# How the gate values of eight sample tokens are scattered in a one-layer decoder step: from eight transfers of 128 partitions to 128 transfers of 8

## The chip, the cores and the metric

The kernel runs on one core of a Trainium2 chip. The metric is the device time of one execution in microseconds (us), lower is better. The core has five engines that matter here: TensorE (PE, matmuls), VectorE (DVE), ScalarE (ACT), GpSimd (POOL) and SyncE (SP, which here only starts transfers). They run their own instruction queues in order and meet on semaphores. "[waits x]" in a list of instructions means a wait on the semaphore x.

## The reference

One decoder layer is computed for 256 prompt tokens and 8 sample tokens (264 in all, model width 2048) that share all weights: an input projection, two attention-like branches and their merge, then a channel mixer called PEER, then a per-layer embedding. The change is in the mixer. For each token eight heads pick 16 experts each out of 128 x 128:

```python
def peer_route(h, w_q, sub_keys):
    q = (h @ w_q).reshape(T, PEER_HEADS, 2, PEER_DK)
    s = jnp.einsum('thpd,hpkd->thpk', q, sub_keys)
    sv, si = lax.top_k(s, PEER_TOPK)
    cand = (sv[:, :, 0, :, None] + sv[:, :, 1, None, :]).reshape(T, PEER_HEADS, PEER_TOPK * PEER_TOPK)
    cv, ci = lax.top_k(cand, PEER_TOPK)
    ia = jnp.take_along_axis(si[:, :, 0], ci // PEER_TOPK, axis=-1)
    ib = jnp.take_along_axis(si[:, :, 1], ci % PEER_TOPK, axis=-1)
    return ia * N_KEYS + ib, jax.nn.softmax(cv, axis=-1)

    # then, over the picked experts of a token:
    act = jax.nn.gelu(jnp.einsum('td,thkd->thk', hi, eu[ii]), approximate=False)
    y   = jnp.einsum('thk,thkd->td', act * gi, ev[ii])
```

## The kernel before

The tokens lie along the free dimension (264 columns), features along the 128 partitions. All fp32 weights stream in blocks of 128x2048 through a ring of four buffers. ScalarE writes a rounded copy of a quarter block (L431), VectorE the remainder (L436), and TensorE multiplies three combinations of the halves (L626 to L628). One block is called a unit.

The mixer does not gather weights. It multiplies all 16384 experts for all tokens, and applies a dense table of gates that is zero where an expert was not picked:

- The first expert loop (`dense("u", 32)`, L1083) has 128 units, each with the scores of 128 experts; ScalarE applies the gelu (L1339), and SyncE stores four units at a time into `acts` in device memory (L552).
- The second expert loop (`outputs`, L1085 to L1098, called at L1100) reads back `acts` and `gates` in groups of four units. GpSimd multiplies the two (L1462), ScalarE (L1355) and VectorE (L2057) split the product, and TensorE multiplies it with `peer_v`.

Between them stands `gates`, a table of 16384 x 264 values in device memory, cleared earlier. While the first loop runs, VectorE computes the picks in the function `routing`, woven between its split instructions by a generator that is advanced by a cost budget for each quarter (L2035 to L2048). It does so for three tiles, c = 0 (tokens 0 to 127, one on each partition), c = 1 (tokens 128 to 255) and c = 2 (8 heads x 8 sample tokens, one pair on each of 64 partitions). For each tile it writes gate values (`RES[c] + 2 * P`) and their linear places in `gates` (`LIN + c * P`, L2029 to L2032), and raises `lin_ready`.

GpSimd adds the values into `gates` by indirect transfers (`add_gates`, L1438 to L1440). One instruction takes one column, so one value from each partition, and the values of one transfer must go to different places:

- For c = 0 and 1 a column is one pick (head h, rank k) of 128 different tokens. There are 128 columns. Two heads can pick the same expert for a token, so behind the sixteen columns of a head GpSimd waits until they have landed (L1448).
- For c = 2 the 64 x 16 tables are first put into another shape. SyncE stores them into `sample_rows` in device memory (L574 to L577) and loads them back turned (L578 to L582), so that the 8 tokens x 16 ranks lie along the 128 partitions and the heads along 8 columns (`LINS`, `GTS`). Then eight transfers do, one for each head, each waiting for the landing of the one before (L1449 to L1453).

GpSimd's queue is in program order: all of c = 0, all of c = 1, c = 2, two loads for the embedding, then the products of the second loop. SyncE's `load_activations(0)` (L554 to L563), which starts the second loop, waits for every one of these transfers (L559).

## Time and profile before

| | |
|---|---|
| runs (three) | 2936.59, 2934.53, 2939.6 us; median 2936.59 |
| profiled execution | 2936.59 us, its span 2934.9 us |
| busy in the span | PE 2809.5 us (96%), DVE 1784.8 (61%), ACT 1229.0 (42%), POOL 593.5 (20%) |
| first expert loop on TensorE | from 1283.8 to 2026.4 us |
| scatter of the gates on GpSimd | 264 indirect transfers, first start 1423.1, last start 2032.9 us |
| second expert loop on TensorE | starts at 2052.9 us |

Times inside the program count from the start of the span. In the timeline a row gives start, duration, engine, line, operation and what it writes and reads; the bracket gives how long the engine sat idle ahead of it and what released it. For GpSimd the duration of a transfer's instruction is the time in which the engine writes its descriptors; the data land later. "issue" is idle time for which the trace shows no wait.

### The profile page before, as it was taken

Reading aid. Unit: us, or ns where it says so; the run is one execution under the profiler, and the core shown is the slowest. Engines: PE = TensorE matmul, PEld = TensorE weight load, DVE = VectorE, ACT = ScalarE, POOL = GpSimd, SP = SyncE. Lnnn points to the kernel's source line nnn. Section 1 sums busy time; section 2 is a strip of 40 time slices with the busy share of each in tenths; the row PEclk is TensorE's granted clock in tenths of the full one; section 3 lists DMA queues with packets and bytes.
Section 4 is the critical chain, followed back from the end, with each engine's and each line's share of the span. In section 5 each row is a group of like instructions: output and inputs, shape, how many; then the busy total and the mean of one; then the engine's idle time right before and its main releaser. Section 6 shows DMA issues by size and latency. Waiting matters only on the chain.

```text
span 2934.9 us, 57573 instructions
## 1 busy us (share of the span) xinstructions
PE 2809.5 (96%) x22051; PEld 2681.2 (91%) x22051; DVE 1784.8 (61%) x3445; ACT 1229.0 (42%) x2123; POOL 593.5 (20%) x457
## 2 busy tenths in 40 slices
PE   6999989989999998999999999996999999999989
PEld 5999957878877887999999999996999999999989
DVE  4467545655353245458886444443788888888854
ACT  4455432023332024444545444443444444444454
POOL 2100012000000000000477677773011111111000
PEclk8999969989999999999999999998999999999999
DMA  5455415545765466755677777776565666666533
GB/s 195 177 185 182 175 64 187 200 163 205 285 251 225 144 215 203 260 187 205 199 211 208 199 206 206 198 208 219 202 231 216 229 223 223 229 233 229 206 119 121
DMA packets 167186, 588.78 MB, mean 201 GB/s; under 512 B 53474, under 2 KB 86514, under 8 KB 114098
## 3 DMA queue, kind: packets, MB, share of 16 engines
q1 hardware_dynamic: 103234, 539.96, 52.1%
q0 software_dynamic: 45808, 26.10, 5.0%
q10 hardware_dynamic: 18048, 21.50, 2.1%
q8 instruction: 52, 0.85, 0.1%
q14 instruction: 44, 0.36, 0.0%
HBM read 543.36 MB, written 44.13 MB: 200 GB/s over the span
## 4 chain that ended last, share of the span: by engine, by line
PE 74%; POOL 14%; DMA 5%; issue 4%; DVE 3%; ACT 0%; SPq 0%; DVEq 0%; POOLq 0%; ACTq 0%
PE ps L626 20%; PE ps L627 19%; PE ps L628 19%; POOL gates L1439 14%; PE ps L1050 4%; DMA gates<-arena 4%; PE ps L860 2%; PE ps L946 1%; PE ps L702 1%; PE ps L686 1%; PE ps L621 1%; PE ps L847 1%; DVE arena L1479 1%; PE ps L983 1%; PE ps L678 1%
## 5 line engine op out<-in xcount | busy, mean ns | idle before, releaser
L436 DVE TENSOR_TENSOR split<-arena,split 128x512 fp32r<-128x512 f32 x1568 | 1140.2, 730 | 790.4 <-ACT split L431 780.0
L431 ACT ACTIVATE split<-arena 128x512 fp32r<-128x512 f32 x1568 | 987.3, 631 | 1259.7 <-PE ps L628 1259.3
L626 PE MATMUL ps<-split 128*128 128x264 f32 x4224 | 1216.9, 288 | 47.1 <-DVE split L436 41.6
L627 PE MATMUL ps<-split 128*128 128x264 f32 x4224 | 1207.0, 286 | 0.0
L628 PE MATMUL ps<-split 128*128 128x264 f32 x4224 | 1205.9, 285 | 0.0
L626 PEld LDWEIGHTS ps<-split 128*128 128x128 f32 x4224 | 806.0, 191 | 72.8 <-DVE split L436 35.6
L627 PEld LDWEIGHTS ps<-split 128*128 128x128 f32 x4224 | 806.7, 191 | 0.5
L628 PEld LDWEIGHTS ps<-split 128*128 128x128 f32 x4224 | 802.4, 190 | 0.0
L626 PE MATMUL ps<-rounded,split 128*128 128x264 f32 x2048 | 583.4, 285 | 26.5 <-DVE rounded L2057 26.5
L627 PE MATMUL ps<-rounded,split 128*128 128x264 f32 x2048 | 583.7, 285 | 0.0
L628 PE MATMUL ps<-rounded,split 128*128 128x264 f32 x2048 | 580.0, 283 | 0.0
L1439 POOL DMA_INDIRECT gates<-arena x264 | 436.1, 1652 | 421.4 <-DVE arena L2032 246.1
L626 PEld LDWEIGHTS ps<-rounded,split 128*128 128x128 f32 x2048 | 386.3, 189 | 26.7 <-issue 26.7
L627 PEld LDWEIGHTS ps<-rounded,split 128*128 128x128 f32 x2048 | 386.2, 189 | 0.0
L628 PEld LDWEIGHTS ps<-rounded,split 128*128 128x128 f32 x2048 | 385.7, 188 | 0.0
L2069 DVE TENSOR_TENSOR arena<-arena,ps 128x264 f32<-128x264 f32 x512 | 216.8, 423 | 0.0
L1462 POOL TENSOR_TENSOR arena<-arena 128x1056 f32<-128x1056 f32 x32 | 78.8, 2464 | 646.7 <-DMA arena<-gates 646.7
L1050 PE MATMUL ps<-arena 128*128 128x264 f32 x512 | 117.0, 391 | 0.7 <-DVE arena L1879 0.7
L1050 PEld LDWEIGHTS ps<-arena 128*128 128x128 f32 x512 | 98.4, 193 | 18.9 <-issue 0.8
L462 POOL DMA_DIRECT2D arena<-in_vx x32 | 16.9, 528 | 273.6 <-PE ps L946 240.3
L1387 POOL MEMSET early<- 128x3088 f32 x1 | 2.7, 2671 | 274.9 <-PE ps L628 274.9
L1307 ACT ACTIVATE split<-arena 128x264 f32 x16 | 6.8, 423 | 122.8 <-DVE arena L1899 122.8
(314 smaller groups left out, 1591.0 us busy)
## 6 DMA issues: line engine op xcount, KB each, us to landing
arena<-in_wd SPq DMA_DIRECT2D x280, 1024.0 KB, 5.6
arena<-in_vd SPq DMA_DIRECT2D x128, 1024.0 KB, 4.8
arena<-in_kx SPq DMA_DIRECT2D x64, 512.0 KB, 4.6
gates<-arena ACTq DMA_DIRECT2D x32, 528.0 KB, 3.2
acts<-arena SPq DMA_DIRECT2D x32, 528.0 KB
arena<-acts SPq DMA_DIRECT2D x32, 528.0 KB, 5.8
arena<-gates SPq DMA_DIRECT2D x32, 528.0 KB, 6.8
arena<-in_vx SPq DMA_DIRECT2D x32, 512.0 KB, 6.7
```

The source lines that it names most:

```text
L431: nc.scalar.activation(ckh(q), at(WR + (s % 4) * D_MODEL + q * QW, QW), ACT.Copy).then_inc(hi_ready, 1)
L436: nc.vector.tensor_tensor(ckl(q), at(WR + (s % 4) * D_MODEL + q * QW, QW), as_f32(ckh(q)), ALU.subtract).then_inc(lo_ready, 1)
L621: last = mm(bank(n)[:, 0:T], ones, blk(SQ, k), start=(k == 0), stop=(k == KT - 1))
L626: mm(out, wh, xh, start=start, stop=False)
L627: mm(out, wh, xl, start=False, stop=False)
L628: return mm(out, wl, xh, start=False, stop=stop)
L678: last = mm(bank(n)[0:count, 0:T], cst(C_SEL + 15 - b, count), at(base + (b % 4) * T, T), start=(b == 0), stop=(b == count - 1))
L860: last = mm(bank(n)[:, i * P:(i + 1) * P], at(lhs + o, P), at(rhs + o, P), start=True, stop=True)
L1050: last = mm(ps[:, n % 4 + 4 * half, 0:T], wr(j)[:, (half * NH + k) * P:(half * NH + k + 1) * P], ot3[:, half * NH + k, :], start=(k == 0), ...
L1439: pool.indirect_dma_start(gate_rows, bass.IndirectOffsetOnAxis(at(places, 1).bitcast(U32), 0), at(values, 1), None, compute_op=ALU.add).th ...
L1462: nc.gpsimd.tensor_tensor(a, a, at(WBUF + b * GRP, GRP), ALU.mult).then_inc(prod_ready, 1)
L2069: V.tensor_tensor(xt3[:, d, :], xt3[:, d, :], ps[:, 4 + q, 0:T], ALU.add).then_inc(y_added, 1)
```

## The change

The shape of the sample tables is now changed on chip and to another layout: 8 tokens on 8 partitions, 128 picks (8 heads x 16 ranks) along 128 columns, as for the other two tiles. VectorE spreads each of the three 64 x 16 tables (first index, second index, gate) into a 64 x 128 table that is zero outside its own head (`LX`), TensorE multiplies a 64 x 8 selector of the token (`ROW_T`) with it in three matmuls that stand in the first expert loop after 56 units (`TURN`), which cuts that loop in two, and VectorE copies the sum out of PSUM (`RT2`) and computes the places from it. SyncE's four small transfers and the internal tensor `sample_rows` are gone. GpSimd treats c = 2 like the other tiles, with 8 instead of 128 partitions: 128 transfers, and a landing wait behind each sixteen.

```diff
--- before.py
+++ after.py
@@ -100,7 +100,7 @@
 
 
 
-EXPS = (19, 43, 51)
+EXPS, TURN = (19, 43, 51), 56
 
 ROUTE_TILES = ((P, NH), (P, NH), (NH * NS, 1))
 
@@ -140,9 +140,7 @@
                 row = 32 * (2 * half + parity) + g
                 c[row, C_OWNH + g] = 1
                 c[row, C_FOLD + 4 * half + g] = 1
-
-    c[:, C_TOK:C_TOK + 2] = i + P * np.arange(2)[None, :]
-    c[:, C_TOK + 2] = SEQ + np.arange(P) % NS
+    c[:, C_TOK:C_TOK + 3] = i + P * np.arange(3)[None, :]
     c[:, C_EPS] = EPS
     c[:, C_EPS128] = P * EPS
     return c
@@ -258,13 +256,10 @@
         gates = nc.dram_tensor("gates", (N_KEYS, P, T), F32, kind="Internal").ap()
         acts = nc.dram_tensor("acts", (N_KEYS // EG, P, EG * T), F32, kind="Internal").ap()
         gate_rows = gates.rearrange("a b (t o) -> (a b t) o", o=1)
-
-        sample_rows = nc.dram_tensor("sample_rows", (2, NH * NS, 16), F32, kind="Internal").ap()
         GRP = EG * T
         ACTR = BIG
-        LINS = BIG + 4 * GRP
-        GTS = LINS + NH
-        LIN = GTS + NH
+        RT2 = BIG + 4 * GRP
+        LIN = RT2 + 384
         LT = LIN + 384
         ABUF = LT + P
         WBUF = ABUF + 2 * GRP
@@ -287,8 +282,10 @@
         CFA = CSB + 128
         CFB = CFA + 128
         RSM = CFB + 128
-        RES = (RSM + 32, CST + C_CAUS, small_base)
+        LX = RSM + 32
+        RES = (LX + 384, CST + C_CAUS, small_base)
         assert RES[0] + 384 <= NF
+        ROW_H, ROW_T = RSM + 8, RSM + 16
 
         GPL = BIG
         WPL = HRAW + KT * T
@@ -360,10 +357,10 @@
         bcx_ready, og_ready = sem("bcx_ready"), sem("og_ready")
         dg_ready, sp_in, sp_exp, sp_ready, of_ready = (sem(n) for n in ("dg_ready", "sp_in", "sp_exp", "sp_ready", "of_ready"))
         mt_ready, x1_ready, x2_ready = sem("mt_ready"), sem("x1_ready"), sem("x2_ready")
-        re_in, re_exp = sem("re_in"), sem("re_exp")
+        re_in, re_exp, res_ready = sem("re_in"), sem("re_exp"), sem("res_ready")
         qz_ready, sel_step = sem("qz_ready"), sem("sel_step")
         oha_ready, ohb_ready = sem("oha_ready"), sem("ohb_ready")
-        rows_out, rows_back, al_ready = sem("rows_out"), sem("rows_back"), sem("al_ready")
+        turned, rows_read, al_ready = sem("turned"), sem("rows_read"), sem("al_ready")
         zero_tile, gates_zero, lin_ready, gates_added = sem("zero_tile"), sem("gates_zero"), sem("lin_ready"), sem("gates_added")
         act_stored, prod_ready = sem("act_stored"), sem("prod_ready")
         aw_loaded = [sem(f"aw_loaded{b}") for b in range(2)]
@@ -556,7 +553,7 @@
                 if g >= 2:
                     sp.wait_ge(al_ready, g - 1)
                 else:
-                    sp.wait_ge(gates_added, 16 * (2 * P + NH))
+                    sp.wait_ge(gates_added, 16 * 3 * P)
                 sp.wait_ge(act_stored, 16 * (g + 1))
                 w = gates[4 * g:4 * g + 4].rearrange("a b t -> b a t")
                 sp.dma_start(at(ABUF + g % 2 * GRP, GRP), acts[g]).then_inc(aw_loaded[g % 2], 16)
@@ -571,15 +568,6 @@
                     load_w(0, 0, s, *((wd, 136 + 4 * (g + 1) + j) if g < 31 else (vd, j)))
                 if g:
                     store_activations(g - 1)
-                if g == 15:
-                    sp.wait_ge(lin_ready, 3)
-                    sp.dma_start(sample_rows[0], at(LIN + 2 * P, 16, NH * NS)).then_inc(rows_out, 16)
-                    sp.dma_start(sample_rows[1], at(RES[2] + 2 * P, 16, NH * NS)).then_inc(rows_out, 16)
-                if g == 16:
-                    sp.wait_ge(rows_out, 32)
-                    for i, dst in enumerate((LINS, GTS)):
-                        sp.dma_start(at(dst, NH), sample_rows[i].rearrange("(h t) k -> (t k) h", t=NS),
-                                     allow_slow_non_contiguous=True).then_inc(rows_back, 16)
             load_activations(0)
             load_activations(1)
             store_activations(31)
@@ -1080,7 +1068,16 @@
 
             for c in range(3):
                 key_scores(c)
-            dense("u", 32)
+            with pe.Fori(0, TURN // 4) as it:
+                for j in range(RING):
+                    split_unit(it, 4, S0["u"] + j, JOB["u"] + j)
+            pe.wait_ge(res_ready, 1)
+            for i in range(3):
+                last = mm(ps[0:NS, 6, i * P:(i + 1) * P], at(ROW_T, NS, 64), at(LX + i * P, P, 64), start=True, stop=True)
+            last.then_inc(turned, 1)
+            with pe.Fori(TURN // 4, 32) as it:
+                for j in range(RING):
+                    split_unit(it, 4, S0["u"] + j, JOB["u"] + j)
 
             def outputs(it, b):
 
@@ -1097,6 +1094,7 @@
                                             j == 0, j == EG - 1)
                         last.then_inc(quarter_done, 1)
 
+            pe.wait_ge(rows_read, 1)
             with pe.Fori(0, 16) as it:
                 for b in range(2):
                     outputs(it, b)
@@ -1434,23 +1432,16 @@
 
 
             pool.wait_ge(gates_zero, 16 * N_KEYS // EG)
-
-            def add_gates(places, values):
-                pool.indirect_dma_start(gate_rows, bass.IndirectOffsetOnAxis(at(places, 1).bitcast(U32), 0),
-                                        at(values, 1), None, compute_op=ALU.add).then_inc(gates_added, 16)
-
-            for c in range(2):
+            for c in range(3):
                 pool.wait_ge(lin_ready, c + 1)
+                m = P if c < 2 else NS
+                source = RES[c] + 2 * P if c < 2 else RT2 + 2 * P
                 for h in range(NH):
-                    for e in range(16 * h, 16 * h + 16):
-                        add_gates(LIN + c * P + e, RES[c] + 2 * P + e)
-                    if c == 0 or h < NH - 1:
-                        pool.wait_ge(gates_added, 16 * (P * c + 16 * h + 16))
-            pool.wait_ge(rows_back, 32)
-            for h in range(NH):
-                if h:
-                    pool.wait_ge(gates_added, 16 * (2 * P + h))
-                add_gates(LINS + h, GTS + h)
+                    for k in range(16):
+                        e = 16 * h + k
+                        pool.indirect_dma_start(gate_rows, bass.IndirectOffsetOnAxis(at(LIN + c * P + e, 1, m).bitcast(U32), 0),
+                                                at(source + e, 1, m), None, compute_op=ALU.add).then_inc(gates_added, 16)
+                    pool.wait_ge(gates_added, 16 * (P * c + 16 * h + 16))
 
             pool.dma_start(at(WPL, PLE_KT * D_MODEL), wple).then_inc(ple_in, 16)
             pool.dma_start(at(PTI, PLE_KT * T), pT).then_inc(ple_in, 16)
@@ -2024,12 +2015,31 @@
                     ch(V.reciprocal(v(RSM, heads), v(RSM, heads)))
                     ins = V.tensor_tensor(gt, gt, v(RSM, heads).unsqueeze(2).broadcast_to([m, heads, 16]), ALU.mult)
                     yield 1.0
-                    ch(ins)
-
-                    row = v(LT, ex)
-                    ch(V.tensor_scalar(row, v(RE, ex), float(P * T), cst(C_TOK + c, 1, m), ALU.mult, ALU.add))
-                    ch(V.scalar_tensor_tensor(out=row, in0=v(RE + P, ex), scalar=float(T), in1=row, op0=ALU.mult, op1=ALU.add))
-                    V.tensor_copy(v(LIN + c * P, ex).bitcast(U32), row).then_inc(lin_ready, 1)
+                    if c == 2:
+                        ch(ins)
+                        V.tensor_reduce(v(ROW_T, NS), cst(C_ID, m, m).rearrange("p (h t) -> p t h", t=NS), AX.X, ALU.add)
+                        ch(V.tensor_reduce(v(ROW_H, NH), cst(C_ID, m, m).rearrange("p (h t) -> p h t", t=NS), AX.X, ALU.add))
+                        yield 0.6
+                        for i in range(3):
+                            ins = V.tensor_tensor(v(LX + i * P, P).rearrange("p (h k) -> p h k", k=16),
+                                                  v(RE + i * P, 16).unsqueeze(1).broadcast_to([m, NH, 16]),
+                                                  v(ROW_H, NH).unsqueeze(2).broadcast_to([m, NH, 16]), ALU.mult)
+                        ins.then_inc(res_ready, 1)
+                        assert unit[0] < TURN, unit
+                        while unit[0] <= TURN:
+                            yield 0.3
+                        dve.wait_ge(turned, 1)
+                        V.tensor_copy(at(RT2, 384, NS), ps[0:NS, 6, 0:384]).then_inc(rows_read, 1)
+                        dve.wait_ge(rows_read, 1)
+                        yield 0.6
+                    else:
+                        ch(ins)
+
+                    m2, firsts = (m, RE) if c < 2 else (NS, RT2)
+                    row = at(LT, P, m2)
+                    ch(V.tensor_scalar(row, at(firsts, P, m2), float(P * T), cst(C_TOK + c, 1, m2), ALU.mult, ALU.add))
+                    ch(V.scalar_tensor_tensor(out=row, in0=at(firsts + P, P, m2), scalar=float(T), in1=row, op0=ALU.mult, op1=ALU.add))
+                    V.tensor_copy(at(LIN + c * P, P, m2).bitcast(U32), row).then_inc(lin_ready, 1)
                     yield 0.9
 
             route = routing()
```

Three places show how the instructions move. First GpSimd's queue at the end of the scatter: the last columns of c = 1, the sample tokens, and the load of `in_wple` for the embedding. Before:

```order
L1439 DMA gates<-arena 4325376x1 [waits gates_added]
L1439 DMA gates<-arena 4325376x1 x15
L1439 DMA gates<-arena 4325376x1 [waits rows_back]
L1439 DMA gates<-arena 4325376x1 [waits gates_added] x7
L1455 DMA arena<-in_wple 128x4096
L1456 DMA arena<-in_pT 128x528
```

The row with `rows_back` is the first sample transfer, the two rows ahead of it are the last sixteen of c = 1. Now, again from the last sixteen of c = 1 on:

```order
L1442 DMA gates<-arena 4325376x1 [waits gates_added]
L1442 DMA gates<-arena 4325376x1 x15
L1442 DMA gates<-arena 4325376x1 [waits lin_ready,gates_added]
L1442 DMA gates<-arena 4325376x1 x15
L1442 DMA gates<-arena 4325376x1 [waits gates_added]
L1442 DMA gates<-arena 4325376x1 x15
```

The row with `lin_ready` begins c = 2. Where one row with `rows_back` and seven rows with `gates_added` stood, sixteen rows stand for each of eight heads, each sixteen with one wait, and the loads for the embedding follow behind them. The tensor names and forms read the same: the form does not tell the number of partitions, which is 128 before and 8 now for c = 2.

Second TensorE's queue between unit 55 and unit 56 of the first expert loop. Now:

```order
L614 MATMUL ps<-split 128x264
L615 MATMUL ps<-split 128x264
L616 MATMUL ps<-split 128x264
L1071 REGISTER_ALU
L1071 COMPARE_AND_BRANCH
L1076 MATMUL ps<-arena 8x128 [waits res_ready]
L1076 MATMUL ps<-arena 8x128 x2
L1078 UNCONDITIONAL_BRANCH
L1078 ISA
L409 ISA [waits evac0]
L614 MATMUL ps<-split 128x264 [waits lo_ready]
```

Before, no instruction stood there, and the loop ran on to its end, where the second expert loop follows:

```order
L626 MATMUL ps<-split 128x264
L627 MATMUL ps<-split 128x264
L628 MATMUL ps<-split 128x264
L646 REGISTER_ALU
L646 COMPARE_AND_BRANCH
L1100 UNCONDITIONAL_BRANCH
L1100 ISA
L1091 ISA [waits al_ready]
```

The new matmuls wait on `res_ready` from VectorE; the rest of the loop stands behind them.

Third SyncE's queue in the middle of the first expert loop, where it loads weights (`in_wd`) and stores activations (`acts`). Before:

```order
L552 DMA acts<-arena 128x1056 [waits evac3]
L576 DMA sample_rows<-arena 64x16 [waits lin_ready]
L577 DMA sample_rows<-arena 64x16
L486 DMA arena<-in_wd 128x2048 [waits lo_ready] x4
L552 DMA acts<-arena 128x1056 [waits evac3]
L581 DMA arena<-sample_rows 128x8x1 [waits rows_out]
L581 DMA arena<-sample_rows 128x8x1
```

Now:

```order
L549 DMA acts<-arena 128x1056 [waits evac3]
L483 DMA arena<-in_wd 128x2048 [waits lo_ready] x4
L549 DMA acts<-arena 128x1056 [waits evac3]
L483 DMA arena<-in_wd 128x2048 [waits lo_ready] x4
L549 DMA acts<-arena 128x1056 [waits evac3]
```

The two stores that waited on `lin_ready` and the two loads that waited on `rows_out` are gone from between the weight loads, and nothing else has changed its place.

## Rows read from the trace of the kernel before

**Rows 1.** The page: busy time of each engine, then the chain that ended last.
```profile
PE 2809.5 (96%) x22051; PEld 2681.2 (91%) x22051; DVE 1784.8 (61%) x3445; ACT 1229.0 (42%) x2123; POOL 593.5 (20%) x457
...
PE 74%; POOL 14%; DMA 5%; issue 4%; DVE 3%; ACT 0%; SPq 0%; DVEq 0%; POOLq 0%; ACTq 0%
PE ps L626 20%; PE ps L627 19%; PE ps L628 19%; POOL gates L1439 14%; PE ps L1050 4%; DMA gates<-arena 4%; PE ps L860 2%; PE ps L946 1%; PE ps L702 1%; PE ps L686 1%; PE ps L621 1%; PE ps L847 1%; DVE arena L1479 1%; PE ps L983 1%; PE ps L678 1%
```

**Rows 2.** Who waited for whom: us in total, times, longest us.
```profile
POOL gates L1439 <- issue: 89.1, 241, 6.6
POOL gates L1439 <- DMA gates<-arena: 86.1, 22, 6.3
...
PE ps L626 <- DVE rounded L2057: 26.5, 1, 26.5
```

**Rows 3.** Timeline, 2026 to 2056: start, duration (us), instruction [idle before <-releaser].
```profile
2026.14 0.28 PE L628 MATMUL ps<-split 128*128 128x264 f32 x1
...
2032.93 1.55 POOL L1439 DMA_INDIRECT gates<-arena  x1 [1.65 <-DMA gates<-arena]
...
2036.04 0.33 SPq L562 DMA_DIRECT2D arena<-acts  x1
...
2046.00 2.41 POOL L1462 TENSOR_TENSOR arena<-arena 128x1056 f32<-128x1056 f32 x1 [10.32 <-DMA arena<-gates]
...
2049.64 3.02 DVE L2057 TENSOR_TENSOR rounded<-arena,rounded 128x1056 fp32r<-128x1056 f32 x1 [21.83 <-ACT rounded L1355]
...
2052.89 0.58 PE L626 MATMUL ps<-rounded,split 128*128 128x264 f32 x1 [26.47 <-DVE rounded L2057]
```

**Rows 4.** Timeline of GpSimd: start and middle of the scatter, then its end.
```profile
1423.14 2.04 POOL L1439 DMA_INDIRECT gates<-arena  x1 [246.15 <-DVE arena L2032]
...
1458.84 2.00 POOL L1439 DMA_INDIRECT gates<-arena  x1 [3.80 <-DMA gates<-arena]
...
1989.75 1.79 POOL L1439 DMA_INDIRECT gates<-arena  x1 [0.30 <-issue]
1991.84 1.55 POOL L1439 DMA_INDIRECT gates<-arena  x1 [0.30 <-issue]
1998.41 1.83 POOL L1439 DMA_INDIRECT gates<-arena  x1 [5.02 <-DMA gates<-arena]
```

**Rows 5.** GpSimd's groups of instructions: busy us, mean ns | idle before, releasers.
```profile
L1439 POOL DMA_INDIRECT gates<-arena x264 | 436.1, 1652 | 421.4 <-DVE arena L2032 246.1 <-issue 89.1 <-DMA gates<-arena 86.1
...
L1385 POOL DMA_DIRECT2D early<-in_lx x64 | 31.1, 486 | 26.6 <-issue 26.6
L462 POOL DMA_DIRECT2D arena<-in_vx x32 | 16.9, 528 | 273.6 <-PE ps L946 240.3 <-issue 33.3
...
L1393 POOL DMA_DIRECT2D o_lf<-arena x1 | 1.0, 1046 | 0.0
```

**Rows 6.** Timeline of SyncE around the bounce of the sample rows.
```profile
1651.69 0.53 SPq L576 DMA_DIRECT2D sample_rows<-arena  x1
...
1674.89 2.58 SPq L581 DMA_DIRECT2D arena<-sample_rows  x2
```

**Rows 7.** Line L2032, then stretches: us, busy of each engine, PEclk, DMA, GB/s.
```profile
L2032 DVE CAST arena<-arena x3: 167/229/230, 1422.0 to 1596.5; 128x128 uint32<-128x128 f32 x2, 64x16 uint32<-64x16 f32 x1
...
1500.00:1600.00 100.00, 100.00 (x830) 100.00 (x829) 79.80 (x190) 53.65 (x92) 76.19 (x45) 1.00 0.74 201
1600.00:1700.00 100.00, 100.00 (x829) 100.00 (x829) 47.84 (x70) 48.37 (x86) 69.49 (x44) 1.00 0.74 203
2053.00:2060.00 7.00, 7.00 (x39) 7.00 (x40) 1.95 (x4) 1.38 (x3) 0.00 (x0) 0.64 0.01 2
```

**Rows 8.** The chain of waits, 1270 to 1285: start us, us, what.
```profile
1271.75 1.05 issue
1272.80 7.38 PE ps L1077 x64
...
1283.82 0.32 PE ps L626
```

## The prediction

> **What bounds the kernel now.** I read the page first. TensorE is busy 96% of the span, and the chain that ended last is 74% TensorE, but 14% of it is a single GpSimd line, L1439, which writes the gate values into device memory by indirect transfers [rows 1]. So there is one stage in which the end is set by GpSimd's queue and not by the matmuls. The reader should see in [rows 1] that 14% of 2934.9 us is about 411 us, which is more than a short handover.
>
> The waits say where it comes to light [rows 2]: TensorE has one idle stretch of 26.5 us put down to DVE L2057, and L1439 waits 22 times for landings of its own transfers (86.1 us in all), and has 241 short gaps called "issue", 89.1 us together. The stretch itself [rows 3] shows what the 26.5 us are: the first expert loop (128 units that multiply by `peer_u`) ends at 2026.4 (2052.89 less 26.47). The last L1439 is issued at 2032.93, and SyncE may read the gates back at 2036.04. The read, the product on GpSimd, the split on ScalarE and VectorE follow, and TensorE starts the second loop at 2052.89. So from the release of SyncE to the matmul there are 16.9 us, and everything after (second loop, norm, embedding) hangs on it. The last 10 us of GpSimd's scatter are already exposed. Any later landing moves the end one for one, and TensorE's slack there is zero.
>
> GpSimd's stage has a simple rhythm [rows 4]: one instruction about every 1.9 us, sixteen of them, then a gap of some 4 us in which it waits for their landing. The first one starts when the first index table is there, after 246 us without work. There are 128 instructions for tokens 0 to 127, 128 for tokens 128 to 255, and 8 for the eight sample tokens. The first 256 run from 1423.14 to 1991.54 (1989.75 + 1.79), 568.4 us. The eight sample ones have a landing wait between each two and take 1991.84 to 2036.0, 44.2 us. By the grouped row [rows 5] the mean of one is 1.652 us. Check: 256 x 1.652 + 241 x 0.370 + 15 waits (86.1 less the seven among the sample ones, from 5.02 [rows 4] to 1.65 [rows 3] and 29.2 together, is 56.9) = 568.8, against 568.4.
>
> **The change, part by part.**
>
> Removed: the bounce of the sample rows through device memory (two stores and two loads on SyncE [rows 6]) and the 8 full-height scatter instructions. The bounce ran at 1651 to 1677, long before GpSimd reached the samples at 1991.84, and TensorE and its weight load are 100% busy in that stretch [rows 7]. It costs nothing now, so removing it brings nothing. On SyncE nothing else is moved: the weight loads around it keep their order.
>
> Added on TensorE at unit 56 and on VectorE: three fp32 matmuls of 8x128, five small reduces and products of 64 rows, one copy out of PSUM. At 7.38 us for 64 matmuls of 128 columns [rows 8] three are 0.35 us, and leaving the loop showed one gap of 1.05 us there. The third index table was ready at 1596.5 [rows 7]; units take (2026.4 - 1283.8)/128 = 5.80 us [rows 3, 8], so unit 56 begins at 1608.7 and the inputs of the turn lie in front of it by program order. The new table comes out two units later, near 1622, some 370 us before GpSimd asks for it. VectorE is 80% busy before 1600 and 48% behind it [rows 7]. Whatever the turn costs (0 to 3 us on TensorE) is hidden a second time, because TensorE will wait for the gates at the end of this loop in any case: its cover is the whole new wait. If that cover were gone it would be 1.4 us. The wait on `rows_read` ahead of the second loop is met 400 us earlier. I put this part at 0.
>
> What counts is GpSimd. Eight issues of 128 partitions become 128 issues of 8 partitions, with one landing wait behind each sixteen. With x for the duration of one new issue, all taken from GpSimd's own rows:
> - start: 1991.54, the end of the last issue for tokens 128 to 255, unchanged;
> - 8 long gaps, one ahead of the samples and seven between groups, at 86.1/22 = 3.91: 31.3 us;
> - 120 short gaps at 89.1/241 = 0.370: 44.4 us;
> - last landing as now: 2036.04 less 2034.48 (2032.93 + 1.55), 1.6 us;
> - 128x.
> Sum: SyncE is released at 2068.8 + 128x instead of 2036.0. The end moves by 32.8 + 128x.
>
> No row shows a scatter of 8 partitions, so x is bounded. The upper end is the same instruction with 128 partitions, 1.652 us [rows 5]: fewer rows can hardly cost more. The lower end is a plain transfer from the same queue: L1385, one row of 4 KB into one partition in 16 pieces, 0.486 us, and L462, a page of 128 rows, 0.528 us [rows 5]. Below that I see nothing but rival 3. Which end is nearer? Between 16 and 128 pieces plain issues grow by only 0.042 us, so the writing of pieces is not what makes the indirect one cost 1.1 us more; the 3 x 128 pieces of 32 bytes of L1393 cost 1.046. The rest is reading and scaling indices: it may be a fixed part of the instruction or 8 to 9 ns for each index, and no row separates the two. The nearest row in kind is the indirect one itself, so I take a little more than the middle (1.07): x = 1.1. Then 128x = 140.8, the move is +173.6 us, GpSimd releases SyncE at 2209.6 and TensorE idles about 200 us instead of 26.5. By x = 0.486 the move is +95.0, by x = 1.652 it is +244.3. The long gaps might shrink with transfers of 8 elements: down to the shortest now, 1.65 [rows 3], that is at most 18 us less.
>
> The Trainium skill (DMA: Bandwidth & Descriptors, "Anatomy of one DMA — SWDGE (gpsimd) path") says that many descriptors can be emitted before their number is felt in the time. The trace agrees for plain transfers (0.486 against 0.528 [rows 5]), and for the indirect one no run here shows it; taken literally it makes x stay near 1.65, which is rival 1. The same section puts a fixed cost of about 2.0 us on a transfer, mostly the receipt of its last write. The long gaps here are 3.91 us in the mean, so the trace has more; by that figure the eight gaps would be some 15 us shorter in all. The sum goes by the rows.
>
> At its restart TensorE has a mean granted clock of 0.64 for the 7 us behind the idle stretch [rows 7], so mostly the lower of its levels (1.2 of 2.4 GHz), with 39 matmuls; at the rate of the stretch from 1500 to 1600 it would be 58, so about 2.3 us are lost. That is already paid now, after 26.5 us of idling; a longer one pays it once as well, and I add nothing.
>
> The profiled execution took 2936.59 us (span 2934.9 and 1.7 around it), which is the median of the runs. So: 2936.6 + 173.6 = 3110 us.
>
> **Rivals.**
> 1. The price of an indirect issue is fixed: x of 1.5 to 1.65. For it: its durations lie on a few values (1.55, 1.79, 2.04) whatever the addresses, and pieces hardly count for plain issues. Against it: an index must be read for each partition. At 1.652: 2936.6 + 244.3 = 3181 us.
> 2. The price falls to that of a plain issue, x about 0.49 and anyway under 0.75: 2936.6 + 95.0 = 3032 us. For it: 1.1 us of extra cost over 128 indices would be a per-index cost, with 8 indices nearly gone. Against it: the plain issues alone differ two-fold by their form (L1385 against L1393), so the form has a price of its own.
> 3. The other side, not slower. Both the issue and the gap behind it are proportional to partitions: (1.652 + 0.370) x 8/128 = 0.126 us for one, 16.2 us for 128, and eight landings at the shortest gap, 13.2 us. Then the release is at 1991.5 + 16.2 + 13.2 + 1.6 = 2022.5, 13.5 us earlier than now: 2923 us. It decides from the point where issue and gap together come under (2036.0 - 1991.5 - 13.2 - 1.6)/128 = 0.23 us. Against it: no GpSimd transfer issue in the trace is under 0.48 us, and the gap alone is 0.30.
> 4. The change doesn't reach the end, because the scatter of samples runs beside the first loop. It would need the third table to be served before the second one's end, and the order of GpSimd's queue excludes it: 2937 us.
>
> **How the numbers follow.** Forecast (x of 0.75 to 1.5; 3065 to 3161 us): 0.61. Rival 1: 0.20. Rival 2: 0.17. Rival 3: 0.01, rival 4: 0.01. The predicted time is 3110 us. The range takes in both bounds of x and a few us beyond them for the gaps: 3025 to 3185 us, which leaves out some 0.1. About 0.2% (6 us) is what can be told from no change for this kernel. Faster 0.01, within 0.01, slower 0.98: all but rivals 3 and 4 lie far above.
>
> **What would show it.** In the profile after, GpSimd's scatter line must have 384 instructions and its last start near 2208; its mean tells x: with 256 at 1.65, a mean of 1.47 says x = 1.1, 1.65 says rival 1, 1.26 says rival 2. TensorE must have one idle stretch of about 200 us ahead of the second expert loop, and no new one at unit 56. The chain's share of that line should rise from 14% to about 19%. The stretch from the release of SyncE to the first matmul of the second loop should still be near 17 us, and the rest behind it as long as now (2934.9 - 2052.9 = 882 us). The forecast is wrong if the mean gap or the landing wait grows with small transfers, if TensorE stalls at unit 56, or if the second loop runs at another clock.

## The result and the profile after

The changed kernel takes 3120.07 us in the median of its runs (3108.74 to 3133.35), the kernel before 2935.56: a ratio of 1.063, with a 95% interval of 1.0585 to 1.0676. The forecast was 3110 us, a ratio of 1.059. The profiled execution took 3116.4 us, its span is 3114.7, which is 179.8 us longer than before.

First the page of the changed kernel: busy time of the engines, then the chain that ended last. Line 1442 of the new file is the scatter, which was line 1439.

```profile
PE 2809.4 (90%) x22057; PEld 2682.6 (86%) x22057; DVE 1784.3 (57%) x3451; ACT 1229.0 (39%) x2123; POOL 753.0 (24%) x577
...
PE 69%; POOL 18%; issue 5%; DMA 4%; DVE 3%; ACT 0%; SPq 0%; DVEq 0%; POOLq 0%; ACTq 0%
PE ps L614 18%; PE ps L615 18%; PE ps L616 18%; POOL gates L1442 18%; PE ps L1038 4%; DMA gates<-arena 3%; PE ps L848 2%; PE ps L934 1%; PE ps L690 1%; PE ps L674 1%; PE ps L609 1%; PE ps L835 1%; DVE arena L1470 1%; PE ps L971 1%; PE ps L666 1%
```

The work of TensorE, VectorE and ScalarE is what it was (2809.4 against 2809.5 us for TensorE [rows 1]); only GpSimd has more, 753.0 against 593.5. The scatter's share of the chain went from 14% to 18%. The waits of the changed kernel (us in total, times, longest) say how it reaches the end:

```profile
POOL gates L1442 <- DVE arena L2042: 246.0, 1, 246.0
...
PE ps L614 <- DVE rounded L2067: 204.4, 1, 204.4
...
POOL gates L1442 <- issue: 126.4, 360, 4.6
...
POOL gates L1442 <- DMA gates<-arena: 68.8, 23, 6.2
```

TensorE's idle stretch ahead of the second loop, 26.5 us before [rows 2], is 204.4 now, 178 us more, and that is the loss. GpSimd's first issue still waits 246 us for the first index table. It starts 1.7 us later than before (1424.84 against 1423.14), and so does the first expert loop, so within the stage nothing moved at the start. The scatter's groups of instructions, first the 256 for tiles 0 and 1, then the 128 for the sample tokens, each with its busy us, its mean in ns and the gaps ahead of its issues:

```profile
L1442 POOL DMA_INDIRECT gates<-arena x256 | 421.6, 1647 | 385.8 <-DVE arena L2042 246.0 <-issue 88.3 <-DMA gates<-arena 51.6
...
L1442 POOL DMA_INDIRECT gates<-arena x128 | 172.8, 1350 | 55.3 <-issue 38.1 <-DMA gates<-arena 17.2
```

An issue of 8 partitions takes 1.350 us, where one of 128 takes 1.647: a sixteenth of the elements for four fifths of the price. And the timeline around the sample tokens, down to the restart of TensorE (start, duration, instruction, idle before it):

```profile
1610.45 0.82 PE L1076 MATMUL ps<-arena 64*8 64x128 f32 x6
...
1984.74 1.55 POOL L1442 DMA_INDIRECT gates<-arena  x1 [0.30 <-issue]
1991.74 1.35 POOL L1442 DMA_INDIRECT gates<-arena  x1 [5.45 <-DMA gates<-arena]
...
2049.57 1.33 POOL L1442 DMA_INDIRECT gates<-arena  x1 [1.50 <-DMA gates<-arena]
...
2213.05 1.34 POOL L1442 DMA_INDIRECT gates<-arena  x1 [0.30 <-issue]
2215.61 0.33 SPq L559 DMA_DIRECT2D arena<-acts  x1
...
2233.48 0.58 PE L614 MATMUL ps<-rounded,split 128*128 128x264 f32 x1 [204.41 <-DVE rounded L2067]
```

It has the same shape as [rows 3, 4], with 128 issues where eight were. Two more things can be read here. The matmuls of the turn (three in the program, six records) stand at 1610.45 with no idle time ahead of them. And behind 2029, when the first loop ends and the weight stream stops, each issue takes 1.33 us and the six waits for sixteen landings only 1.50 to 1.69.

### The profile page after: what moved, and what is told of

Same layout as the page of the kernel before. It is cut to its first block, busy times and chain, and to the rows that moved or that the text cites. A ratio compares the mean times of both kernels' runs of the same rounds, so it can differ in the third digit from the quotient of the medians.

```text
span 3114.7 us, 57711 instructions
## 1 busy us (share of the span) xinstructions
PE 2809.4 (90%) x22057; PEld 2682.6 (86%) x22057; DVE 1784.3 (57%) x3451; ACT 1229.0 (39%) x2123; POOL 753.0 (24%) x577
## 4 chain that ended last, share of the span: by engine, by line
PE 69%; POOL 18%; issue 5%; DMA 4%; DVE 3%; ACT 0%; SPq 0%; DVEq 0%; POOLq 0%; ACTq 0%
PE ps L614 18%; PE ps L615 18%; PE ps L616 18%; POOL gates L1442 18%; PE ps L1038 4%; DMA gates<-arena 3%; PE ps L848 2%; PE ps L934 1%; PE ps L690 1%; PE ps L674 1%; PE ps L609 1%; PE ps L835 1%; DVE arena L1470 1%; PE ps L971 1%; PE ps L666 1%
## 5 line engine op out<-in xcount | busy, mean ns | idle before, releaser
L614 PE MATMUL ps<-rounded,split 128*128 128x264 f32 x2048 | 583.0, 285 | 204.4 <-DVE rounded L2067 204.4
L1442 POOL DMA_INDIRECT gates<-arena x384 | 594.4, 1548 | 441.1 <-DVE arena L2042 246.0
L2067 DVE TENSOR_TENSOR rounded<-arena,rounded 128x1056 fp32r<-128x1056 f32 x32 | 42.0, 1314 | 199.8 <-ACT rounded L1353 199.8
L1353 ACT ACTIVATE rounded<-arena 128x1056 fp32r<-128x1056 f32 x32 | 34.3, 1072 | 199.1 <-POOL arena L1453 199.1
```

The costliest lines, as they stand in the source:

```text
L614: mm(out, wh, xh, start=start, stop=False)
L1353: A(rd_(AH + b * GRP, GRP), at(ABUF + b * GRP, GRP), ACT.Copy).then_inc(ah_ready, 1)
L1442: pool.indirect_dma_start(gate_rows, bass.IndirectOffsetOnAxis(at(LIN + c * P + e, 1, m).bitcast(U32), 0), at(source + e, 1, m), None, com ...
L2067: V.tensor_tensor(rd_(AL + b * GRP, GRP), at(ABUF + b * GRP, GRP), as_f32(rd_(AH + b * GRP, GRP)), ALU.subtract).then_inc(al_ready, 1)
```

## The experiments

Theory A is that of the forecast: the whole loss is GpSimd's queue, in which 128 issues replace eight, and each is dear by itself, however few elements it moves. There are rivals. The turn on TensorE or the cut loop may cost part of it (B). The landing waits may be the price, and not the issues (H). And the price of one issue may go by the number of its indices (E), or be flat with a step at some number of partitions (D).

### The turn alone

The kernel before with everything that the change adds on TensorE and VectorE, but with its own scatter:

```diff
-            dense("u", 32)
+            with pe.Fori(0, TURN // 4) as it: ...
+            pe.wait_ge(res_ready, 1)
+            for i in range(3): last = mm(ps[0:NS, 6, ...], at(ROW_T, NS, 64), at(LX + i * P, P, 64), ...)
+            last.then_inc(turned, 1)
+            with pe.Fori(TURN // 4, 32) as it: ...
             # routing, behind the third lin_ready: the spread tables, the wait on turned, the copy out of PSUM
```

> The kernel before with the turn on chip added (spread tables, the three matmuls after unit 56, the loop cut in two, the copy out of PSUM, the wait on rows_read) and its result unused; the bounce and the eight transfers of 128 partitions stay. Theory A (all of the 180 us is GpSimd's queue of 128 added issues, the turn is free): within 6 us of the kernel before, the last scatter start near 2033 and TensorE's idle stretch near 26 us. Rival B (the turn or the cut loop costs part of it): slower by over 6 us, with idle time of TensorE at unit 56.

Measured: 2936.1 us, a ratio of 1.0004 (0.9994 to 1.0014). Its waits have the old stretch:

```profile
PE ps L630 <- DVE rounded L2086: 26.8, 1, 26.8
```

The turn costs the kernel nothing, and rival B falls. On TensorE it is not free. The first matmul of the first expert loop, in the changed kernel and then in this run, and the first of the second loop in this run are these:

```profile
1285.52 0.32 PE ps L614
...
1281.55 0.32 PE ps L630
...
2051.86 0.58 PE L630 MATMUL ps<-rounded,split 128*128 128x264 f32 x1 [26.75 <-DVE rounded L2086]
```

So the first loop takes 743.56 us here (1281.55 to 2051.86 less 26.75), and 743.55 in the changed kernel (1285.52 to 2233.48 less 204.41), where it was 742.60 before (1283.82 to 2026.42 [rows 3, 8]). The turn is 0.95 us on TensorE, and the wait for the gates hides it. This run still has the bounce through device memory and the changed kernel has not, so taking the bounce out brought TensorE nothing either.

### No scatter of the sample tokens

```diff
-            for c in range(3):
+            for c in range(2):
                 pool.wait_ge(lin_ready, c + 1)
 ...                 (in load_activations, on SyncE)
-                    sp.wait_ge(gates_added, 16 * 3 * P)
+                    sp.wait_ge(gates_added, 16 * 2 * P)
```

> The changed kernel without the 128 transfers of the sample tokens (c = 2 is left out of the scatter, so the sample rows of the output lack the mixer). Theory A: the whole loss goes and more: the gates have landed near 1990, SyncE is only then held by its own queue (it passed its last store of the first loop at 2022.4 before), the second loop starts near 2040, 13 us earlier than before, so about 2923 us. Rival C (the last landing alone rules the handover): no idle at all, second loop from 2027, about 2910 us. Rival B: stays above 2941 us.

Measured: 2923.93 us, ratio 0.9964 (0.9951 to 0.9977). The timeline of the handover in this kernel:

```profile
2018.36 0.43 SPq L549 DMA_DIRECT2D acts<-arena  x1
...
2018.90 0.37 SPq L559 DMA_DIRECT2D arena<-acts  x1
...
2028.03 2.41 POOL L1453 TENSOR_TENSOR arena<-arena 128x1056 f32<-128x1056 f32 x1 [37.26 <-DMA arena<-gates]
...
2034.66 0.58 PE L614 MATMUL ps<-rounded,split 128*128 128x264 f32 x1 [12.30 <-DVE rounded L2067]
```

Without the 128 issues all of the loss is gone, and 12 us more. It is theory A's number. Rival B falls once more, and so does rival C of this run, since TensorE still idles 12.3 us. The trace explains that rest: the gates had landed by 1989.6, 29 us earlier, but SyncE reads them back only at 2018.90, right behind a store of the first loop, and the chain from there to the matmul takes 15.8 us. So with the scatter out of the way the order of SyncE's queue is the next bound.

### Six sizes of an issue

```diff
-                m = P if c < 2 else NS
                 for h in range(NH):
+                    m = ((128, 64), (32, 16), (8, 2))[c][h // 4]
```

> The changed kernel with other partition counts in the scatter: heads 0 to 3 and 4 to 7 take 128 and 64 partitions in tile 0, 32 and 16 in tile 1, 8 and 2 in tile 2 (the other tokens' gates are left out). Theory A (an issue has a fixed price of about 1.32 us and under 2 ns for each partition): means of about 1.65, 1.53, 1.47, 1.45, 1.34, 1.32 us, total about 30 us shorter than the changed kernel, 3085 us. Rival D (flat up to some count, a step behind it): 1.34 for every count but 128, plus the 0.1 us that issues get under weight traffic. Rival E (per index, forecast's x = 1.1 at 8): far steeper, 16 partitions well under 1.2 us.

Measured: 3058.48 us in the middle of two runs (ratio 1.042). Each row below is one stretch of four heads, in the order 128, 64, 32, 16, 8 (with the end of the weight stream in it) and 2 partitions; the columns are busy us, mean ns, and the idle time before them:

```profile
L1442 POOL DMA_INDIRECT gates<-arena x64 | 107.1, 1673 | 278.6 <-DVE arena L2042 246.3 <-issue 19.9 <-DMA gates<-arena 12.4
...
L1442 POOL DMA_INDIRECT gates<-arena x64 | 96.1, 1501 | 33.6 <-issue 18.3 <-DMA gates<-arena 15.3
...
L1442 POOL DMA_INDIRECT gates<-arena x64 | 88.8, 1388 | 29.4 <-issue 19.7 <-DMA gates<-arena 9.7
...
L1442 POOL DMA_INDIRECT gates<-arena x64 | 86.6, 1353 | 30.7 <-issue 18.3 <-DMA gates<-arena 12.4
...
L1442 POOL DMA_INDIRECT gates<-arena x64 | 90.3, 1411 | 32.4 <-issue 19.9 <-DMA gates<-arena 12.5
...
L1442 POOL DMA_INDIRECT gates<-arena x64 | 85.3, 1333 | 24.3 <-issue 18.3 <-DMA gates<-arena 6.1
```

The shortest durations of the six are 1.55, 1.42, 1.32, 1.29, 1.34 and 1.33 us. From 16 to 128 partitions the price rises by 0.26 us, some 2.3 ns for each; below 16 it doesn't fall, but is a little higher. So an issue has a floor of 1.3 us, four fifths of the price of a full one. Rivals E and D both fall. The Trainium skill (DMA: Bandwidth & Descriptors, "Anatomy of one DMA — SWDGE (gpsimd) path") says that many descriptors may be emitted before their number is felt. For the indirect form the trace agrees in the main: 112 more partitions cost 0.26 us on top of 1.29, which is little, but not nothing.

The total was 27 us below what was expected, for which only the issues had been reckoned. Against the changed kernel the span is 62.7 us shorter (3052.0 and 3114.7). The issues are 40.3 us of this (554.1 and 594.4 in sum), and the gaps 12.4 (182.8 and 195.2, which is 126.4 + 68.8). Another 8.0 us lie behind the scatter, where nothing was changed. First this kernel from SyncE's release to the matmul, then two rows of the changed one:

```profile
2161.24 0.33 SPq L559 DMA_DIRECT2D arena<-acts  x1
...
2163.08 0.62 POOL L1446 DMA_DIRECT2D arena<-in_wple  x1 [3.06 <-issue]
...
2166.02 2.41 POOL L1453 TENSOR_TENSOR arena<-arena 128x1056 f32<-128x1056 f32 x1 [1.75 <-DMA arena<-gates]
...
2171.15 0.58 PE L614 MATMUL ps<-rounded,split 128*128 128x264 f32 x1 [143.82 <-DVE rounded L2067]
...
2215.89 0.64 POOL L1446 DMA_DIRECT2D arena<-in_wple  x1 [1.50 <-DMA gates<-arena]
...
2226.57 2.41 POOL L1453 TENSOR_TENSOR arena<-arena 128x1056 f32<-128x1056 f32 x1 [9.48 <-DMA arena<-gates]
```

Here it is 9.9 us from the release to the matmul, and 17.9 in the changed kernel. What differs is the order: there GpSimd's load for the embedding (`in_wple`, 2 MB) is issued 0.09 us ahead of SyncE's first load of `gates` (2215.98), here behind all four of SyncE's loads (the last at 2162.64), and the product starts 4.8 us behind the release instead of 11.0. VectorE's split is shorter too, 1.26 us against 3.03. In the kernel before the same load is issued at 2033.91, ahead of SyncE as well, and the product takes 10.0 us to start. So up to 8 us of the way from the release to the matmul, before and after the change, may be the price of this load. No run moved it alone, so this isn't shown.

### The sample tokens between the prompt tiles

```diff
-            for c in range(3):
+            for o, c in enumerate((0, 2, 1)):
-                    pool.wait_ge(gates_added, 16 * (P * c + 16 * h + 16))
+                    pool.wait_ge(gates_added, 16 * (P * o + 16 * h + 16))
```

> The changed kernel with the sample tokens scattered between the two prompt tiles instead of behind them. The landing waits of the 8-partition groups fell to 1.50 us where the weight stream stood still, 3.91 in the mean before. Theory F (quiet transfer engines make the wait short): the 8-partition groups, now beside the weight stream, wait 3 to 4 us again, and the 128-partition groups behind 2026 about 1.5 to 2 us; total within 10 us of the changed kernel. Rival G (few elements make it short): the 8-partition groups still wait 1.5 to 2.5 us beside the weights and the 128-partition groups near 4 us in the quiet. The mean issue of 8 partitions should be about 1.43 beside the weights, that of 128 partitions 1.55 in the quiet.

Measured: 3118.92 us in the middle of two runs (ratio 1.0626), which lies within the spread of the changed kernel. The scatter's groups, first 8 partitions beside the weight stream, then 128 partitions in the quiet behind it:

```profile
L1442 POOL DMA_INDIRECT gates<-arena x128 | 183.1, 1430 | 66.1 <-issue 42.5 <-DMA gates<-arena 23.6
...
L1442 POOL DMA_INDIRECT gates<-arena x96 | 148.8, 1550 | 46.8 <-issue 32.0 <-DMA gates<-arena 14.8
```

and landing waits of its timeline, the shortest and a long one behind 8 partitions, then one behind 128:

```profile
1763.24 1.33 POOL L1442 DMA_INDIRECT gates<-arena  x1 [1.51 <-DMA gates<-arena]
...
1917.39 1.34 POOL L1442 DMA_INDIRECT gates<-arena  x1 [4.30 <-DMA gates<-arena]
...
2055.92 1.55 POOL L1442 DMA_INDIRECT gates<-arena  x1 [1.66 <-DMA gates<-arena]
```

The place of the 8-partition group doesn't matter for the end, since GpSimd's queue is a sum. While the weight stream and the other engines run, the mean issue is 0.10 us longer (1.43 against 1.33 for 8 partitions, 1.65 against 1.55 for 128). But the usual issue is as long as in the quiet: of the 128 with 8 partitions 102 take about 1.33 us and 26 up to 1.85, and none of the 96 with 128 partitions in the quiet is over 1.57. On the waits theory F is mostly right: in the quiet the five that follow a 128-partition group there are 1.63 to 1.71 us, and the changed kernel's behind 8 partitions 1.50 to 1.69. Beside the weights the 8-partition ones are 1.51 to 4.59, in the mean 3.0, and the 128-partition ones of tile 0 are 1.61 to 5.99, in the mean 3.8. So the traffic has the larger part; in the quiet the size is worth 0.1 us or so, and beside the weights eight waits of each kind, so widely spread, don't tell.

### The waits taken away, the issues kept

```diff
+            for i in range(16):
+                for c, h in ([(0, i)] if i < 8 else [(1, i - 8), (2, i - 8)]):
+                    ... (the sixteen issues of head h of tile c, done += 16)
+                pool.wait_ge(gates_added, 16 * done)
```

> The changed kernel with the sixteen transfers of 8 partitions of a head issued right behind the sixteen of the same head for tokens 128 to 255, and one landing wait behind the 32 (they go to other tokens, so to other places). All 128 issues stay, eight landing waits go. Theory A (the issues are the price: 128 x (1.35 + 0.30) is 211 us, the waits 17 us): about 17 to 25 us faster than the changed kernel, 3100 us. Rival H (the waits, or the small transfers standing alone, are the price): far more comes back, 3000 us or less.

Measured: 3103.88 us (ratio 1.056, 1.0545 to 1.0575), 16 us under the changed kernel. Its waits:

```profile
PE ps L614 <- DVE rounded L2069: 194.8, 1, 194.8
...
POOL gates L1443 <- issue: 132.8, 368, 5.1
POOL gates L1443 <- DMA gates<-arena: 50.8, 15, 6.1
```

Eight waits fewer (15, where the changed kernel has 23 and 68.8 us) give back little, and TensorE still idles 194.8 us. This is near theory A's 3100 us, and rival H falls.

### Toward a faster kernel

What the experiments say of the kernel before is that its scatter ended 10 us behind the first loop because the sample transfers waited for each other (seven waits, 29 us), and that SyncE's queue comes next. Sample tokens and prompt tokens go to other places of `gates`, so a sample transfer may share the wait of a prompt group:

```diff
+                if c == 1:
+                    pool.wait_ge(rows_back, 32)
 ...
                     for e in range(16 * h, 16 * h + 16):
                         add_gates(LIN + c * P + e, RES[c] + 2 * P + e)
+                    if c == 1:
+                        add_gates(LINS + h, GTS + h)
 ...                 (the wait counts what is issued; the eight lone transfers behind the loop are gone)
```

> The kernel before with its eight sample transfers of 128 partitions each issued behind the sixteen of a head of tile 1, under the same landing wait, so that seven waits and the tail go. 264 issues at 1.65 and 0.37 and 15 waits of 3.8 from 1423 land near 2010. Theory A: SyncE, held by its own queue until about 2022, reads back at once, and TensorE idles 12 us instead of 26.5, as without the samples: about 2923 us. Rival: seventeen transfers in flight make the waits longer by more than they save, 2936 us.

Measured: 2921.16 us, ratio 0.9948 (0.9935 to 0.9961). Then SyncE reads back earlier:

```diff
                     load_w(0, 0, s, *((wd, 136 + 4 * (g + 1) + j) if g < 31 else (vd, j)))
+                    if g == 31 and j in (1, 2):
+                        load_activations(j - 1)
 ...
-            load_activations(0)
-            load_activations(1)
```

> The same, and SyncE reads back the first two groups of gates and activations between the last weight loads of the first loop (near 2011 and 2016 us) instead of behind them. Theory A: the handover runs under the first loop's last units until ScalarE and VectorE, which come to the split of the product in their queues only after unit 127 (2027.4), end it near 2031.5; TensorE idles about 5 us: about 2915 us. Rival: the scatter is not down by 2011, SyncE's wait holds back the weight load behind it, and it is no faster than the run without the early loads.

Measured: 2914.30 us, ratio 0.9922 (0.9909 to 0.9935). TensorE's wait, 12.3 us in the run before (`joined`), is 3.9 in this one, by its timeline:

```profile
2011.92 0.37 SPq L562 DMA_DIRECT2D arena<-acts  x1
...
2020.99 2.94 POOL L1463 TENSOR_TENSOR arena<-arena 128x1056 f32<-128x1056 f32 x1 [16.64 <-DMA arena<-gates]
...
2028.05 0.37 ACT L1339 ACTIVATE arena<-ps 128x264 f32<-128x264 f32 x1
2028.32 1.07 ACT L1355 ACTIVATE rounded<-arena 128x1056 fp32r<-128x1056 f32 x1
...
2029.86 1.25 DVE L2058 TENSOR_TENSOR rounded<-arena,rounded 128x1056 fp32r<-128x1056 f32 x1
...
2031.34 0.38 PE L626 MATMUL ps<-rounded,split 128*128 128x264 f32 x1 [3.87 <-DVE rounded L2058]
```

The product is done at 2023.9, but ScalarE comes to its split only behind the last gelu of the first loop (2028.05). Last, heads 4 to 7 of tile 0 share their wait with heads 0 to 3 of tile 1:

```diff
+            groups = [[(0, h)] for h in range(4)] + [[(0, h + 4), (1, h)] for h in range(4)] \
+                + [[(1, h), (2, h), (2, h - 4)] for h in range(4, 8)]
```

> The same, and heads 4 to 7 of tile 0 share their landing wait with heads 0 to 3 of tile 1, so four more waits go and the scatter is down some 15 us earlier, near 1995. Theory A: the end is by then set by ScalarE's and VectorE's queues behind unit 127, so no more than 3 us over the run before, 2913 to 2915 us. Rival: release of SyncE still decides, and it is some 5 us faster.

Measured: 2913.32 us, ratio 0.9919 (0.9906 to 0.9932), which can't be told from the run before it. TensorE's wait there is 4.6 us. As expected, the scatter no longer decides. These two are 0.8% faster than the kernel before and 6.6% than the changed one.

## Why the prediction held, and where it did not

The mechanism, the place and the sign were as forecast, and the total came within 10 us of the median. But four terms of the sum were mis-sized, in both directions, and that they nearly cancelled is luck.

- Bound by the scatter, one for one to the end: right. SyncE is released at 2215.61 instead of 2036.04, 179.6 us later, and the span grew by 179.8. That is 177.9 more idle time of TensorE, 1.7 us that already lay ahead of the first loop, 0.95 for the turn in it, and 0.8 less behind the restart. From the release to the matmul it is 17.9 us (16.9 before), and from there to the end 881.2 (882.0 before).
- The turn at 0: right, and hidden by the wait for the gates, as forecast. Without that cover it would be 0.95 us, where the prediction had 1.4. The turn stood at 1610.45, against 1608.7 forecast. The removed bounce brings nothing: the first loop is as long with the turn and the bounce as with the turn alone (743.56 and 743.55 us).
- x, the price of one issue: forecast 1.1 us, measured 1.350. This step was wrong by 32.0 us in 128 issues. I took a little more than the middle between a plain transfer and the full indirect one, so that 120 partitions fewer would save 0.55 us. The six sizes show some 2.3 ns for each partition above 16 and a floor of 1.3 us, and 120 fewer save 0.22 (in the quiet) to 0.30. The plain transfers' indifference to their pieces, which stood in my rows [rows 5], pointed there.
- The eight long gaps at 3.91 us: 31.3 forecast, 17.2 measured. The mean was taken beside the weight stream, and six of the eight new waits are in the quiet that the delay itself makes. The prediction named a saving of up to 18 us and left it out of the sum. The Trainium skill (DMA: Bandwidth & Descriptors, "Anatomy of one DMA — SWDGE (gpsimd) path") has about 2.0 us fixed for a transfer, mostly the receipt of the last write; the quiet waits of 1.50 to 1.71 us behind the last issue are near that, and those beside the weights, 3.0 and 3.8 in the mean, are not.
- The 120 short gaps at 0.370: 44.4 forecast, 38.1 measured, for the same kind of reason: the mean held a few long gaps.
- The start of the sample tokens: 1991.54 forecast as unchanged, 1986.29 measured (1984.74 + 1.55). The first 256 issues took 561.5 us instead of 568.4, with landing waits of 51.6 against 56.9.
- Together: 2209.6 + 32.0 - 14.1 - 6.3 - 5.3, and 0.4 less at the last landing, gives 2215.5, against 2215.61. With x alone put right the release would have been forecast 26 us too late; as it was, 32.0 us too little and 26.1 too much cancelled to 6 us, by luck and not by knowledge of the price.
- The clock at the restart: nearly the same price as before, as forecast. In the 7 us from 0.11 us behind the first matmul there are 45 matmuls at a granted clock of 0.75, against 39 at 0.64 before [rows 7], although TensorE had idled almost eight times as long:

```profile
2233.59:2240.59 7.00, 7.00 (x45) 7.00 (x46) 2.25 (x5) 1.89 (x3) 0.00 (x0) 0.75 0.00 0
```

  By the rate of 8.3 matmuls for each us at the full clock 1.6 us are lost where 2.3 were, which is about the 0.8 us by which the rest is shorter. Why the full clock comes sooner is open.
- Rivals 1 (x of 1.5 or more) and 2 (under 0.75) are refuted by the mean of 1.350, rival 3 by the floor of 1.3 us, rival 4 by the idle stretch. The reason given for rival 1, that the price of an indirect issue is mostly fixed, is nevertheless nearer to the six sizes than a price halfway between the bounds.
- Two slips in the working, on which nothing hangs: the first check sum comes to 569.0 us and not 568.8, and an instruction comes every 2.0 us in the mean (1.652 + 0.370), not 1.9.

## What to carry to other kernels

In this kernel an indirect scatter from GpSimd is paid by the instruction. So fill all 128 partitions, even at the price of a bounce through device memory that lies beside other work, since 8 transfers of 128 did in 44 us what 128 transfers of 8 did in 224 (1991.74 to 2215.61). Transfers that can't touch the same place should share one landing wait. And when a queue of one engine ends a stage, look at the queue of the one that reads its result: here SyncE's order was worth another 7 us once the scatter was out of the way, and a large load issued just ahead of the read of the result may be worth as much.

## What the runs showed of the hardware that was not expected

- An indirect issue of 16 partitions is the cheapest at 1.29 us; 8 and 2 partitions take 1.33 to 1.34, although they move less.
- The same issue is 0.10 us longer in the mean beside a weight stream of some 200 GB/s and the work of the other engines than in the quiet, at 8 and at 128 partitions. It is a part of the issues that takes longer (26 of 128 at 8 partitions, none in the quiet), not each of them. Which of the two causes it was not tried.
- Among the gaps of 0.30 us between two issues a few of 1.6 to 6.6 us stand at nearly fixed places of the queue: behind the 60th issue in all ten kernels, and behind the 113th and 120th in nine of them, but not in the one with six sizes, whose issues there have 64 partitions and not 128. No wait of the program stands there; the cause is open.
